# Stick-breaking step and first norm: a new order, and one matmul operand summed ahead on VectorE

## The edit

In the stick-breaking windows the order of a round becomes Z of step s, V of step s-2, C of step s-1, then all tiles. On ScalarE, softplus of step s moves behind the weights of step s-1. In C, four matmuls on top of the two triangular ones (two with the running sum, two with the pair's other block) become two: VectorE forms `later[z]` = other block times 0 or 1 + running sum beforehand, ahead of the round's tiles in its order. GpSimd clears 128 more columns of the running sum, for which the wider sum is read. The wait for `later` stands after the triangular matmuls.

In the first norm, x has four buffers in place of three, the squares are written to a junk tile (so ScalarE no longer waits for the transposes, and VectorE does), and the first loads of x and of the second weight slab are issued one after the other's landing. The first weight slab has another place, and the first cache load of v is issued later.

```diff
@@ order of a round
+        if m_ and s_ >= lag_:
+            add_values(ev_, g_, s_ - lag_)
+        if m_ and 1 <= s_ <= NSTEP:
+            ev_.append(("C", s_ - 1))
         for part_ in range(2):
...
-            if part_ == 0 and m_ and 1 <= s_ <= NSTEP:
-                ev_.append(("C", s_ - 1))
-            if part_ == 1 and s_ >= lag_:
-                ev_.append(("V", s_ - lag_))
...
+            if part_ == 1 and not m_ and s_ >= lag_:
+                add_values(ev_, g_, s_ - lag_)
@@ pool_sum_sb
+            if lo:
+                pool.memset(new[:, lo - 128:lo], 0.0)
@@ pe_suffix_sb
             if pp < first:
-                lo1 = step_lo(base, pp + 1)
-                pe.wait_ge(s_S, SUM_NO[divmod(PRIOR[g, s], NSTEP)])
                 for z in range(2):
-                    pe.matmul(out=o[z][:, lo1:512], lhsT=minus_ones, rhs=Srun[(first - pp) % 2][:, lo1:512], start=False, stop=False, skip_group_check=True)
+                    pe.wait_ge(s_T, LATER_NO[g, s] - 1 + z)
+                    pe.matmul(out=o[z][:, lo:512], lhsT=minus_ones, rhs=later[z][:, lo:512], start=False, stop=True,
+                              skip_group_check=True).then_inc(s_c, 1)
+                return
             for z in range(2):
                 pe.matmul(out=o[z][:, lo:512], lhsT=minus_other_first(pp) if z else minus_own_first(pp), rhs=sp_[1 - z][:, lo:512],
                           start=False, stop=True, skip_group_check=True).then_inc(s_c, 1)
+        def dve_later_sb(dve, g, s):
+
+            kind, hh, base, pp = STEPS[1][s]
+            first = 7 if base else 3
+            if kind == "c" or pp == first:
+                return
+            n = NSTEP * g + s
+            lo = step_lo(base, pp)
+            dve.wait_ge(s_sp, 2 * n + 2)
+            dve.wait_ge(s_S, SUM_NO[divmod(PRIOR[g, s], NSTEP)])
+            dve.wait_ge(s_c, 2 * PRIOR[g, s] + 2)
+            for z in range(2):
+                c = (pp + z) % 2
+                dve.scalar_tensor_tensor(out=later[z][:, lo:512], in0=spb[n % 2][1 - z][:, lo:512], scalar=evod[:, c:c + 1],
+                                         in1=Srun[(first - pp) % 2][:, lo:512], op0=ALU.mult, op1=ALU.add).then_inc(s_T, 1)
@@ act_window (softplus, split from the exp of Z)
                 elif what == "Z" and sb:
                     act_scores_sb(act, g, x)
+                    if x == 0:
+                        act_softplus_sb(act, g, 0)
...
                 elif what == "C":
                     act_weights_sb(act, g, x)
+                    if x + 1 < NSTEP:
+                        act_softplus_sb(act, g, x + 1)
@@ dve_window
+                elif what == "Z" and x:
+                    dve_later_sb(dve, g, x - 1)
@@ load_first_slabs
-            for q in range(4):
-                slab_quarter(pool, 0, w_in0[0], q)
             pool.wait_ge(s_wfl, 16)
             pool.tensor_copy(out=slab_view(1, 16, 264)[:, :, 256:264], in_=wf32).then_inc(s_wf, 1)
+            for q in range(4):
+                pool.wait_ge(s_slab[1][q], 16)
+                slab_quarter(pool, 0, w_in0[0], q)
@@ sp_norm0
-                if k >= 3:
-                    sp.wait_ge(s_xn, k - 2)
-                sp.dma_start(out=xt[k % 3][0:rows, :], in_=xall[i * 128:i * 128 + rows, :]).then_inc(s_xt[k % 3], 16)
+                if 1 <= k <= 2:
+                    sp.wait_ge(s_xt[k - 1], 16)
+                if k >= 4:
+                    sp.wait_ge(s_xn, k - 3)
+                sp.dma_start(out=xt[k % 4][0:rows, :], in_=xall[i * 128:i * 128 + rows, :]).then_inc(s_xt[k % 4], 16)
@@ act_norm0
-                if k >= 2:
-                    act.wait_ge(s_tp, 2 * (k - 1))
-                act.activation(out=xn[k % 2][0:rows, :], in_=xt[k % 3][0:rows, :], func=AF.Square,
+                act.activation(out=junk0[0:rows, :], in_=xt[k % 4][0:rows, :], func=AF.Square,
@@ dve_norm0
+                if k >= 2:
+                    dve.wait_ge(s_tp, 2 * (k - 1))
@@ pool_norm0 (to the end of the first window)
-                load_cache_v(pool, 0)
```

More of the change, by code:

```diff
@@ L145, with add_values @@
 GATE_OF = {}
+def add_values(ev, g, s):
+    kind, hh, base, pp = STEPS[GROUPS[g][0]][s]
+    last = 0 if GROUPS[g][0] else 7 if base else 3
+    assert all((g, h, 2) in GATE_OF for h in range(2)) if kind == "c" else (
+        pp != last or all((g, hh, c) in GATE_OF for c in gate_chunks(base)))
+    ev.append(("V", s))
+    if kind == "c":
+        STREAM_TILE[g, s] = new_tile("S", g, hh, 0)[1]
 for g_ in range(8):
@@ L229 @@
             pn_ += 1
+LATER_NO = {}
+later_ = 0
 sum_, sum1_, last_ = 0, 0, None
@@ L235 @@
         PRIOR[g_, s_] = last_
+        later_ += 2 * (pp_ < (7 if b_ else 3))
+        LATER_NO[g_, s_] = later_
         if pp_ > 0:
@@ L365, in build_program @@
         lngbT = main.take([128, 64], F32)
-        scratch = main.take([128, 16], F32)
+        scratch = main.take([128, 14], F32)
+        evod = view_at(main.top - 8, [128, 2], F32)
         slab_off = main.top
@@ L385, in build_program @@
         Kc = rC.take([128, 8, 256], BF16)
+        kv_off = rC.top
         KcT = rC.take([128, 2, 1024], BF16)
         Vc = rC.take([128, 8, 256], BF16)
+        first_k = view_at(kv_off, [128, 4096], BF16)
         rowf = rC.take([128, 32], F32)
@@ L395, in build_program @@
         Srun = [rC.take([128, 512], F16) for _ in range(2)]
+        Frow0 = rC.take([128, 512], F32)
+        later = [Frow0.bitcast(F16)[:, 512 * z:512 * z + 512] for z in range(2)]
         recip = view_at(sums_off, [128, 512], F32)
         quot = view_at(sums_off + 2048, [128, 512], F32)
-        Frow = [rC.take([128, 512], F32), view_at(sums_off + 4096, [128, 512], F32)]
+        Frow = [Frow0, view_at(sums_off + 4096, [128, 512], F32)]
         s_slab = [[sem(f"slab{i}_{q}_landed") for q in range(4)] for i in range(NSLAB)]
@@ L405, in slab_view @@
             if n == 0:
-                raw = mixT.rearrange("p a b -> p (a b)")[:, 6 * D:8 * D]
+                raw = first_k
             return raw[:, 0:rows * ncols].rearrange("p (c n) -> p c n", c=rows)
@@ L462, in join_pool @@
             pool.wait_ge(s_stage, 5 * k)
-        xt = [mixT.rearrange("p a b -> p (a b)")[:, 2 * D * k:2 * D * (k + 1)].bitcast(F32) for k in range(3)]
+        xt = [mixT.rearrange("p a b -> p (a b)")[:, 2 * D * k:2 * D * (k + 1)].bitcast(F32) for k in range(4)]
+        junk0 = QT[1].rearrange("p a b -> p (a b)")[:, 0:D]
         xn = [KT[1].rearrange("p a b -> p (a b)")[:, k * D:(k + 1) * D] for k in range(2)]
@@ L483, in build_program @@
         s_cstb = sem("const_bf16_made")
-        s_xt = [sem(f"xt{b}_landed") for b in range(3)]
+        s_xt = [sem(f"xt{b}_landed") for b in range(4)]
         s_rstd = sem("norm0_act_steps")
@@ L508, in sp_norm0 @@
         def sp_norm0(sp, p):
-            for k in (range(3) if p == 0 else (p + 2,)):
+            for k in (range(4) if p == 0 else (p + 3,)):
                 if k > 16:
@@ L544, in act_norm0 @@
         def act_norm0(act, p):
-            for k in ((0, 1) if p == 0 else (p + 1,)):
+            for k in (range(3) if p == 0 else (p + 2,)):
                 if k > 16:
@@ L549, in act_norm0 @@
                 r = ssq[0:rows, k:k + 1]
-                act.wait_ge(s_xt[k % 3], 16 * (k // 3 + 1))
-                if k >= 2:
-                    act.wait_ge(s_tp, 2 * (k - 1))
-                act.activation(out=xn[k % 2][0:rows, :], in_=xt[k % 3][0:rows, :], func=AF.Square,
+                act.wait_ge(s_xt[k % 4], 16 * (k // 4 + 1))
+                act.activation(out=junk0[0:rows, :], in_=xt[k % 4][0:rows, :], func=AF.Square,
                                accum_out=r).then_inc(s_rstd, 1)
@@ L577, in dve_norm0 @@
                 dve.wait_ge(s_rstd, 3 * k + 3)
-                dve.tensor_scalar(out=xn[k % 2][0:rows, :], in0=xt[k % 3][0:rows, :], scalar1=ssq[0:rows, k:k + 1],
+                if k >= 2:
+                    dve.wait_ge(s_tp, 2 * (k - 1))
+                dve.tensor_scalar(out=xn[k % 2][0:rows, :], in0=xt[k % 4][0:rows, :], scalar1=ssq[0:rows, k:k + 1],
                                   scalar2=None, op0=ALU.mult).then_inc(s_xn, 1)
@@ L614, in dve_forget @@
             dve.wait_ge(s_lnw, 16)
+            dve.tensor_copy(out=evod[:, 0:1], in_=cst_f[:, NBC + NHC + C_EV, 0:1])
+            dve.tensor_copy(out=evod[:, 1:2], in_=cst_f[:, NBC + NHC + C_OD, 0:1])
             dve.tensor_copy(out=ident_f, in_=cst_f[:, NBC + NHC + C_ID, :])
@@ L675, in build_program @@
         s_sp = sem("sb_softplus_made")
+        s_T = sem("sb_later_sums_made")
         s_S = sem("sb_running_sum_made")
@@ L783, in dve_tile @@
                 k = fox_half(g, hh, i)
-                if k == 1:
+                if k == 0:
+                    dve.wait_ge(s_c, 2 * (NSTEP * NSB - 1))
+                elif k == 1:
                     dve.wait_ge(s_S, SUM_TOTAL)
@@ L984, in act_scores_sb, with act_softplus_sb @@
                 act.activation(out=ubuf[z][0:rows, cs], in_=o[z][0:rows, cs], func=AF.Exp).then_inc(s_e, 1)
```

(8 more changed lines are left out.)

## What the kernel has to compute

```python
def rmsnorm(x, g):
    x32 = x.astype(jnp.float32)
    y = x32 * lax.rsqrt(jnp.mean(x32 * x32, axis=-1, keepdims=True) + RMS_EPS)
    return (y * g.astype(jnp.float32)).astype(x.dtype)

def sb_core(q, k, v, qpos, kpos):
    z = jnp.einsum('bqhd,bkhd->bhqk', q, k).astype(jnp.float32) * ATTN_SCALE
    before = kpos[None, :] < qpos[:, None]
    log_stay = jnp.where(before, jax.nn.log_sigmoid(-z), 0.0)
    after = lax.cumsum(log_stay, axis=3, reverse=True) - log_stay
    a = jnp.where(before, jnp.exp(jax.nn.log_sigmoid(z) + after), 0.0)
    return jnp.einsum('bhqk,bkhd->bqhd', a.astype(v.dtype), v)
...
p = rmsnorm(hp, norm0_g) @ w_in0     # q, k, v, gate of 8 forgetting and 8 stick-breaking heads
```

## Where the time went without the edit

| | before |
|---|---|
| time, median of 3 | 2438.33 us (2432.12 to 2835.36) |
| the profiled execution, its own time | 2436.82 us |
| span of its slowest core | 2435.3 us |
| spans of the 8 cores | 2424.3 to 2435.3 us |
| mean granted clock of the cores | 0.982 to 0.989 |
| PE busy | 2305.2 us, 95% |
| ACT / DVE / POOL busy | 34% / 27% / 18% |
| chain that ended last | PE 86%, ACT 5%, issue 4%, DVE 2%, DMA 2% |

### One profiled run, no edit

One profiled execution on the slowest core, in us unless ns is written; L12 is line 12 of the kernel. 1 busy time (PEld: TensorE's weight loads), 2 busy tenths in 40 slices (PEclk: granted clock), 3 DMA queues, 4 the chain that ended last, 5 costly groups with the idle time before them and its releaser, 6 DMA issues.

```text
span 2435.3 us, 49721 instructions; the slowest of 8 cores (2424.3 to 2435.3 us)
## 1 busy us (share of the span) xinstructions
PE 2305.2 (95%) x17460; PEld 1576.4 (65%) x17578; DVE 660.8 (27%) x1288; ACT 817.3 (34%) x2189; POOL 437.0 (18%) x603
## 2 busy tenths in 40 slices
PE   4799999999999999999979999999999999999998
PEld 3565766657666676766644478887666666665564
DVE  3551111111112343444442420003322222211114
ACT  2335555455554434344351134443000000001111
POOL 0012323223231010010011001115222322210000
PEclk9899999999999999999989999999999999999999
DMA  7653435324354343444577433444554555416453
GB/s 188 183 110 56 83 56 91 69 55 82 59 86 68 60 84 69 80 84 85 89 119 193 147 89 65 70 71 77 96 85 70 85 84 101 68 31 139 103 110 148
DMA packets 105000, 224.63 MB, mean 92 GB/s; under 512 B 16512, under 2 KB 41664, under 8 KB 99008
## 3 DMA queue, kind: packets, MB, share of 16 engines
q0 software_dynamic: 63936, 142.63, 36.9%
q1 hardware_dynamic: 37792, 76.43, 9.6%
q10 hardware_dynamic: 3040, 2.39, 0.3%
HBM read 327.28 MB, written 36.73 MB: 149 GB/s over the span
## 4 chain that ended last, share of the span: by engine, by line
PE 86%; ACT 5%; issue 4%; DVE 2%; DMA 2%; ACTq 1%; POOL 0%; DVEq 0%; SPq 0%; POOLq 0%
PE bank L1680 20%; PE bank L736 14%; PE bank L743 13%; PE bank L1616 10%; PE bank L1898 10%; PE bank L1402 5%; DMA arena<-w_in 1%; PE bank L963 1%; PE bank L1038 1%; PE bank L708 1%; PE bank L1197 1%; PE bank L1045 1%; ACT arena L1058 1%; PE bank L1043 1%; PE bank L1195 1%
## 5 line engine op out<-in xcount | busy, mean ns | idle before, releaser
L1680 PE MATMUL bank<-arena 128*128 128x368 bf16 (+1 forms) x3072 | 477.6, 317 | 0.0
L743 PE MATMUL bank<-arena 128*128 128x256 bf16 (+3 forms) x3328 | 410.7, 280 | 25.3 <-DMA arena<-w_in 11.2
L1680 PEld LDWEIGHTS bank<-arena 128*128 128x128 bf16 x3072 | 297.9, 98 | 169.4 <-issue 0.2
L743 PEld LDWEIGHTS bank<-arena 128*128 128x128 bf16 (+1 forms) x3328 | 328.6, 101 | 90.9 <-issue 35.2
L736 PE MATMUL bank<-arena 128*128 128x368 bf16 (+2 forms) x2024 | 373.8, 339 | 2.3 <-issue 1.4
L736 PEld LDWEIGHTS bank<-arena 128*128 128x128 bf16 x2048 | 200.7, 100 | 149.3 <-issue 16.5
L1616 PE MATMUL bank<-arena 128*128 128x256 bf16 (+1 forms) x2304 | 255.2, 273 | 1.5 <-DVE arena L1447 1.5
L1898 PE MATMUL bank<-arena 128*128 128x448 bf16 (+5 forms) x1440 | 250.5, 337 | 0.0
L1616 PEld LDWEIGHTS bank<-arena 128*128 128x128 bf16 (+1 forms) x2304 | 226.1, 99 | 30.3 <-issue 7.0
L1898 PEld LDWEIGHTS bank<-arena 128*128 128x128 bf16 (+1 forms) x1440 | 142.1, 99 | 108.2 <-issue 3.0
L428 POOL DMA_DIRECT2D arena<-w_in x192 | 104.1, 560 | 591.8 <-PE bank L1616 311.7
(11 more groups left out here) (181 smaller groups left out, 2276.0 us busy)
## 6 DMA issues: line engine op xcount, KB each, us to landing
arena<-w_in POOLq DMA_DIRECT2D x320, 256.0 KB, 7.8
arena<-xall SPq DMA_DIRECT2D x24, 1024.0 KB, 6.8
arena<-w_out POOLq DMA_DIRECT2D x12, 896.0 KB, 16.8
arena<-csk POOLq DMA_DIRECT2D x16, 512.0 KB, 5.5
arena<-csv POOLq DMA_DIRECT2D x16, 512.0 KB, 6.6
arena<-cfk POOLq DMA_DIRECT2D x16, 512.0 KB, 5.7
arena<-cfv POOLq DMA_DIRECT2D x16, 512.0 KB, 7.1
arena<-w_out POOLq DMA_DIRECT2D x8, 1024.0 KB, 12.1
```

Of the source, the lines that this page charges most:

```text
L743: ins = pe.matmul(out=bk[0:rows, 0:264 if n == 1 else 256], lhsT=hT[:, c, t0:t0 + rows], rhs=w[:, c, :], start=(c == 0), stop=(c == 15))
L1680: ins = pe.matmul(out=o, lhsT=slab[:, k, wc], rhs=h1T[:, k, t0:t1], start=(k == 0), stop=(k == 15))
```

## Timing with the edit

Slower: a run takes 2.3% more time than it did.

The changed kernel took 2496.18 us, the median of 4 runs (2486.37 to 2514.01); the kernel before took 2447.61 us, also of 4. The ratio is 1.0228, with a 95% interval of 1.012 to 1.0337: slower beyond the noise, though whether by over 2% is left open. In some executions cores are granted less clock for a long stretch: medians here include the slowest of these (one of before, 2835.36 us), ratios leave them out, and both traces are read on core 3 (2432.4 us before, 2477.0 us after), since cores 6 and 7 of the changed kernel's profiled execution (2514.01 us) had 0.81 of full clock for 150 us behind the attention windows.

The account below looks back on a forecast made before the run. TensorE was taken to bound the stick-breaking windows, busy 211.3 of 220 us. Gains of 24 us (matmuls), 15 us (order) and 7 us (first norm) summed to 46 us, giving 2392 us, range 2370 to 2420.

Parts of the forecast that it names:

- 24 us for the matmuls taken out of C: Stick-breaking windows, TensorE: one pair of matmuls leaves each of 80 steps, 57,344 columns together, worth 24 us.
- 27 us of waits for the weights, most of them to go: Stick-breaking windows: TensorE's waits of 20.9 and 6.4 us for the weights before the next scores mostly go.
- The 15 us of the forecast: Stick-breaking windows, new order of a round: gain left from 27 us of weight waits after 12 us of new waits.
- 12 us for the new waits: Stick-breaking windows: softplus follows the weights and VectorE evicts the last tile before `later`; new TensorE waits estimated at 12 us.
- VectorE had room: Stick-breaking windows: VectorE, busy 39 of 220 us, was said to have room for the 160 new operations.
- 7 us for the first norm: First norm: of 13.7 us of transposes' waits that can shrink, as squares no longer wait for transposes, 7 us gained.
- the weights' 11.2 us: First norm: the 11.2 us wait for weights hardly changes, as the second slab is needed right behind the first.
- The strongest way to the other side: Stick-breaking windows: 80 steps stall about 0.7 us or more, 56 us, start 10 us late; 2446 us. Slower by over 2%: 0.02.

## Looking back

### Why the prediction was wrong

The forecast was 2392 us (2370 to 2420), faster by a sum of 24 + 15 + 7 = 46 us. Measured were 2496.18 us and a ratio of 1.0228 (1.012 to 1.0337): slower.

The main cause: the operand `later` that VectorE sums stands in VectorE's order behind the last projection tile of the round before, while the new order puts C (the suffix sums, which read it) right behind Z (scores) and V (values). All that covers the chain (evict or gate the last tile, then two operations of 0.71 to 0.82 us) is Z, V and C's triangular matmuls, 1.3 us of TensorE's work in the round looked at. On core 3 TensorE waited for it 111 times, 61.9 us in all. With the operand's operations and their waits taken out (the other block left out of the sum, the same matmuls on TensorE) the stick-breaking windows went from 682.7 to 576.6 us, so the operand cost 106.1 us. Making the same operand ahead of the last tile brought the windows to 639.7 us, and starting GpSimd's sum only behind it as well to 587.2 us and the kernel to 0.975 of the time before.

Point by point:

- **24 us for the matmuls taken out of C: right.** On core 3, of two kernels without the operand, the one with two of these matmuls in a step took 21.3 us less in the windows than the one with four.
- **27 us of waits for the weights, most of them to go: right in kind, somewhat too high.** With the new order and the old four matmuls the windows took 597.9 us against 615.2 before, 17.3 us of gain, and TensorE's waits for the weights ahead of the scores fell from 28.7 to 9.2 us. The 15 us of the forecast are no match for this: they were 27 less the 12 for new waits, and that kernel has no waits for an operand.
- **12 us for the new waits: this step failed.** "VectorE evicts the last tile before it makes `later`, and PE has only Z, V and the triangular matmuls to cover that": the place was seen and the chain was not added up. In the trace of before a 256-column eviction took 0.42 us and VectorE's other operations of 512 columns 0.68 to 0.69 us, and the operand needs two in a row; that is an estimate of 1.8 us against 1.3 us of cover. Such plain rounds cost 29.8 us in 81 waits. A gate tile puts three ScalarE operations of 0.5 us in front, and behind these stood 32.1 us in 30 waits, up to 2.0 us each. The argument that VectorE had room (39 of 220 us busy) was no argument: it stood idle for 4.35 us in the very round in which TensorE waited 1.99 us for it.
- **What a wait costs beyond itself was left out.** The 106.1 us are 63.4 us more idle time of TensorE (80.16 against 16.72 us in the kernel without the operand) and 42.7 us more busy time. Part of the latter is the clock. It was 1.00 in the windows of the kernel without the operand and 0.98 in the changed one; two hundredths of 682.7 us are 14 us, an estimate. Busy time by stretch of the changed kernel, core 3, right behind a wait of 2.00 us on a gate round, shows one such fall:

```profile
500.00:504.00 4.00, 1.83 (x12) 0.85 (x10) 1.58 (x3) 2.50 (x6) 0.00 (x0) 1.00 0.10 32
504.00:508.00 4.00, 3.96 (x19) 2.58 (x20) 0.10 (x1) 1.95 (x4) 1.46 (x2) 0.57 0.00 0
508.00:512.00 4.00, 3.40 (x16) 1.29 (x14) 1.81 (x3) 3.46 (x7) 0.60 (x1) 1.00 0.10 33
```

  TensorE was busy for 1.83 of 4 us; in the next stretch the granted clock was 0.57 on the mean, for the most part the lower of its two levels, 1.2 GHz, and the 16 matmuls of a 256-column tile took 3.41 us where they take 1.91 us at 2.4 GHz. The Trainium skill, "TensorE: Matmul & The Clock Gate", Part 1, says that the gate passes half of the pulses after TensorE was idle and all of them when it was busy. This trace agrees on the two levels, with 0.57 behind the wait and 1.00 after, but TensorE had still been busy for 1.83 us of the 4 us ahead of the fall. About another 14 us are in the matmuls that wait: the 160 that read `later` were busy for 56.9 us, and their like for 42.4 us in the kernel without the operand. The groups of the 96 full-width ones on core 3, first of the changed kernel, then of the one without the operand (count, busy us, mean ns of one, idle before):

```profile
L1077 PE MATMUL bank<-arena 128*128 128x512 f16 x96 | 37.5, 391 | 41.9 <-DVE arena L1097 40.6
L1077 PE MATMUL bank<-arena 128*128 128x512 f16 x96 | 28.5, 379 | 0.0
```

  One of them took nearly the same time, 391 against 379 ns, but together they were busy for 37.5 against 28.5 us: a matmul that starts behind a wait has none in front that it overlaps with. Some 14 us of the busy time stay without a name.
- **7 us for the first norm: right in direction, mis-sized.** With the old norm put back the first window took 166.6 us in place of 146.8, so it is worth 19.8 us on core 3, where the same first window took from 139.0 to 146.8 us over six kernels. The forecast left the weights' 11.2 us as they were and took half of the 13.7 us that the transposes waited beyond the first load. On core 3 the wait for weights fell from 11.2 to 5.4 us, the one of the transposes beyond the first load from 14.7 to 6.6 us, and TensorE's busy time from 114.3 to 105.8 us. A new wait for ScalarE's evictions, 13.0 us, took part of it back.
- **The strongest way to the other side** was that each of 80 steps stalls for 0.7 us or more on the chain weights, softplus, GpSimd's sum, `later`, with a late start on top; it was put near 2446 us, which is still within 2%. The size of the stall was near, 61.9 / 80 = 0.77 us, but the chain was another: VectorE was idle for 0.1 us in all ahead of its operations for `later`, so what they waited for was the tile ahead of them in VectorE's order. The start came sooner and not later, and the price was 106.1 / 80 = 1.33 us a step, as a wait costs busy time too. The 0.02 for slower by over 2% was far too small for a chain that had not been added up.

The gains alone come to 17.3 + 21.3 + 19.8 = 58 us on core 3. The prediction had 58 us too, as 27 + 24 + 7; that the sums agree is luck, as the order gave less and the norm more. What turned the sign is the 12 us for the new waits. Where the operand is made ahead of the last tile and GpSimd's sum starts behind it, it costs 10.6 us (587.2 against 576.6 us), about what had been put down for it, and the median of that kernel was 2394.09 us. That this is next to the forecast of 2392 us for the other placement is partly luck: the first window of that run was 7.8 us shorter than in the changed kernel, by no edit.

### What to carry to other kernels

When a matmul's operand moves to another engine, write down the two chains between the same two events: what that engine has to finish in its own order before the operand is there, and what TensorE has to do until it wants it. A share of idle time says nothing about this; the place in the order does, and the last piece of work ahead of that place (here a gate with three steps on a third engine) sets the wait. Put the operand ahead of work that nobody waits for. Then look at its length again in its new place: here GpSimd started on the same signal, and it grew from 823 to 1252 ns until one wait parted the two.

### What the runs showed of the hardware

VectorE and GpSimd slowed each other where both read two tensors from SBUF, and VectorE paid most of it. With the operand made ahead of the last tile, VectorE's operation of 512 columns took 748 ns on the mean where GpSimd was held back, and 1252 ns where both started on the same semaphore. Of GpSimd's two additions of 512 columns the first stayed as it was (1157 against 1150 ns), and the second took 1372 in place of 1152 ns. These are its groups for the second addition (busy us, mean ns), on core 3, first where both start together:

```profile
L1052 POOL TENSOR_TENSOR arena<-arena 128x512 f16<-128x512 f16 x24 | 32.9, 1372 | 3.4
```

and where GpSimd waits for VectorE:

```profile
L1054 POOL TENSOR_TENSOR arena<-arena 128x512 f16<-128x512 f16 x24 | 27.6, 1152 | 3.4
```

The Trainium skill, "SBUF — State Buffer", section "Who interferes with whom", says that a VectorE instruction with two SBUF inputs contends with a GpSimd instruction that reads SBUF, since its second input comes through an interface that they share. The runs agree on that, with 1252 against 748 ns. The section says too that the order of issue decides who blocks. No row here shows the order of issue; by the recorded starts VectorE's operation was 0.02 us ahead of GpSimd's in one round (405.80 and 405.82 us), and yet two of VectorE's took 3.28 us in place of 1.41, while the first addition of GpSimd took its usual 1.15 us.

The stick-breaking windows had a mean clock of 1.00 before the change and 0.98 with it on core 3, though TensorE was still busy for 602.5 of 682.7 us; 0.57 over 4 us stood right behind a wait of 2.00 us. That many short waits would cost clock as well had not been expected.
